# The RMSNorm of each 512-token tile, issued within the stage that produces the residual

## The chip, the cores and the metric

One Trainium2 chip, all eight cores. Each core runs the same program on one sequence of the batch of eight, with no traffic between cores. The metric is the device time of one execution in microseconds, that of the slowest core. Engines: PE multiplies matrices, ACT applies functions, DVE does elementwise work, POOL and SP here only issue transfers.

## What is computed

Four layers of a decoder trunk on x (8 x 2048 x 1024). The reference, cut to its skeleton:

```python
def rms_norm(x, g):
    xf = x.astype(jnp.float32)
    y = xf * lax.rsqrt(jnp.mean(xf * xf, axis=-1, keepdims=True) + EPS)
    return (y * g.astype(jnp.float32)).astype(x.dtype)

def reference(x, p, ...):
    for i in range(DEPTH):                      # DEPTH = 4
        h = rms_norm(x, norm_mix[i])
        x = x + mixer_block(h, ...)             # four branches, gates, then @ w_out
        h = rms_norm(x, norm_mlp[i])
        x = x + jnp.square(jax.nn.relu(h @ w_up[i])) @ w_down[i]
        h = rms_norm(x, norm_ple[i])
        x = x + (p[i] @ w_ple[i]) * jax.nn.sigmoid(h @ w_ple_gate[i])
    return rms_norm(x, norm_final)
```

So there are thirteen norms over the 1024 channels of each token: three in each layer and a final one.

## The kernel before

Data lie channel-major: 1024 channels are NJ = 8 blocks of 128 partitions, 2048 tokens are TT = 4 tiles of 512. The residual `xT` (float32) and the normed activations `hT` (bfloat16) stay in SBUF whole, each as 8 x 4 pieces (j, tt). Weights come in slabs through a ring of five, issued on POOL.

The program is a list of operations for each engine in the order in which the Python code emits them (`P.op`); each engine works through its list in that order, and a dependency on another engine becomes a wait on that engine's semaphore. Three rotations matter: eight PSUM banks (`next_bank`), two float32 scratch tiles TF (`next_tf`) and two bfloat16 tiles TB (`next_tb`). A rotation is a dependency too: an operation that writes a TF tile waits for the last reader of that tile.

`rmsnorm` (lines 212 to 236) does for each token tile tt in turn: eight squares on ACT into TB (L217), each summed over channels by a matmul with a matrix of ones on PE (L219), accumulated in one bank; the square root on ACT into TF (L222); the reciprocal on DVE in place (L224); eight multiplications on DVE into hT (L233; for the final norm into xT itself, L228). The text calls the squares with their matmuls a pass of PE, and the reciprocal with its eight multiplications a finishing pass of DVE.

Within a layer the steps run in the order of lines 599 to 601: `load_layer_params` (transfers of small parameters on POOL and SP, six DVE operations on them, of which L376 masks `wsm`, one matmul of `wsm` with ones on PE (L379), four DVE operations on `cst`), `rmsnorm`, four branches each followed by a merge, `out_proj`, `ffn`, `ple`. `ffn` and `ple` begin with their own `rmsnorm`.

The three stages that write the residual have the same outer form: for each pair jp of output blocks (four pairs), for each tile tt (four), for each of the two blocks j, one group of matmuls into a bank, then an addition into xT (j, tt). In `out_proj` (L533) and the down half of `ffn` (L559) a group is eight matmuls of 128x512 that read `M_sb`, and DVE's addition is all that follows. In `ple` a group is eight matmuls of the gate, which read hT, and two of the projection, then a sigmoid on ACT into a TF tile (L577), a multiplication on DVE (L579) and the addition (L581). After the last pair (jp = 3, j = 6 and 7) of a tile tt all eight blocks of that tile's residual are final.

Of the kernel before, what the change touches and what calls it, by code (L numbers as in the profile page):

```python
# [14 lines left out]
NJ = 8  # L15
TT = 4
# [8 lines left out]
V_NMIX, V_NMLP, V_NPLE = 0, 8, 16  # L25
V_CB, V_CLG, V_CLB, V_PS, V_GG, V_GB = 24, 28, 32, 36, 40, 44
V_SC, V_CW, V_NF = 48, 60, 184
# [55 lines left out]
def build_program(n_layers, first_layer=0, do_final=True, dbg_steps=None):  # L83
# [127 lines left out]

    def rmsnorm(l, gcol, final=False):
        for tt in range(TT):
            bank = next_bank()
            for j in range(NJ):
                tb = next_tb()
                P.op("act", lambda e, j=j, tt=tt, tb=tb: e.activation(out=TB[:, tb, :], in_=xT[:, j, ts(tt)], func=AF.Square),  # L217
                     reads=[("x", j, tt)], writes=[("TB", tb)])
                P.op("pe", lambda e, j=j, tb=tb, bank=bank: e.matmul(ps[bank][:], lhsT=ones[:], rhs=TB[:, tb, :], start=(j == 0), stop=(j == NJ - 1)),  # L219
                     reads=[("TB", tb), ("ones",)], writes=[("ps", bank)])  # L220
            tf = next_tf()
            P.op("act", lambda e, tf=tf, bank=bank: e.activation(out=TF[:, tf, :], in_=ps[bank][:], func=AF.Sqrt, scale=1.0 / D, bias=epsc[:, 0:1]),  # L222
                 reads=[("ps", bank), ("epsc",)], writes=[("TF", tf)])
            P.op("dve", lambda e, tf=tf: e.reciprocal(out=TF[:, tf, :], in_=TF[:, tf, :]),  # L224
                 reads=[("TF", tf)], writes=[("TF", tf)])
            for j in range(NJ):
                if final:
                    P.op("dve", lambda e, j=j, tt=tt, tf=tf: e.scalar_tensor_tensor(  # L228
                        out=xT[:, j, ts(tt)], in0=xT[:, j, ts(tt)], scalar=vcol(l, gcol + j), in1=TF[:, tf, :],
                        op0=ALU.mult, op1=ALU.mult),  # L230
                        reads=[("x", j, tt), ("TF", tf), ("vecs",)], writes=[("x", j, tt)])
                else:
                    P.op("dve", lambda e, j=j, tt=tt, tf=tf: e.scalar_tensor_tensor(  # L233
                        out=hT[:, j, ts(tt)], in0=xT[:, j, ts(tt)], scalar=vcol(l, gcol + j), in1=TF[:, tf, :],
                        op0=ALU.mult, op1=ALU.mult),
                        reads=[("x", j, tt), ("TF", tf), ("vecs",)], writes=[("h", j, tt)])
# [283 lines left out]
                P.op("dve", lambda e, tf=tf, bu=bu, g=g, tt=tt: e.tensor_tensor(out=G[:, g, gs(tt)], in0=ps[bu][:], in1=TF[:, tf, :], op=ALU.mult),  # L520
                     reads=[("ps", bu), ("TF", tf)], writes=[("G", g, tt)])

    def out_proj(l):
        for jp in range(NJ // 2):
            s, v = load_slab(w_out_d[l, :, jp * 256:jp * 256 + 256].rearrange("(kc p) j -> p kc j", p=128), 256)
            for tt, j in [(tt, j) for tt in range(TT) for j in (2 * jp, 2 * jp + 1)]:
                bank = next_bank()
                pairs = [(v[:, kc, (j % 2) * 128:(j % 2) * 128 + 128], Mb[:, kc, ts(tt)]) for kc in range(NJ)]
                rd = [("ring", s)]
                for kc in range(NJ):  # L530
                    rd += Mkeys_b(kc, tt)
                mm_group(ps[bank][:], pairs, rd, bank)
                P.op("dve", lambda e, bank=bank, j=j, tt=tt: e.tensor_tensor(out=xT[:, j, ts(tt)], in0=ps[bank][:], in1=xT[:, j, ts(tt)], op=ALU.add),  # L533
                     reads=[("ps", bank), ("x", j, tt)], writes=[("x", j, tt)])

    def ffn(l):
        rmsnorm(l, V_NMLP)
        for fb in range(4):
            for ocp in range(NJ // 2):
                c0 = fb * 1024 + ocp * 256  # L540
                s, v = load_slab(w_up_d[l, :, c0:c0 + 256].rearrange("(kc p) j -> p kc j", p=128), 256)
                for tt, oc in [(tt, oc) for tt in range(TT) for oc in (2 * ocp, 2 * ocp + 1)]:
                    bank = next_bank()
                    proj_group(v, s, (oc % 2) * 128, tt, bank)
                    tf = next_tf()
                    P.op("act", lambda e, tf=tf, bank=bank: e.activation(out=TF[:, tf, :], in_=ps[bank][:], func=AF.Relu),  # L546
                         reads=[("ps", bank)], writes=[("TF", tf)])
                    P.op("dve", lambda e, tf=tf, bank=bank, oc=oc, tt=tt: e.tensor_tensor(out=Mb[:, oc, ts(tt)], in0=ps[bank][:], in1=TF[:, tf, :], op=ALU.mult),  # L548
                         reads=[("ps", bank), ("TF", tf)], writes=Mkeys_b(oc, tt))
            for jp in range(NJ // 2):  # L550
                s, v = load_slab(w_dn_d[l, fb * 1024:(fb + 1) * 1024, jp * 256:jp * 256 + 256].rearrange("(kc p) j -> p kc j", p=128), 256)
                for tt, j in [(tt, j) for tt in range(TT) for j in (2 * jp, 2 * jp + 1)]:
                    bank = next_bank()
                    pairs = [(v[:, kc, (j % 2) * 128:(j % 2) * 128 + 128], Mb[:, kc, ts(tt)]) for kc in range(NJ)]
                    rd = [("ring", s)]
                    for kc in range(NJ):
                        rd += Mkeys_b(kc, tt)
                    mm_group(ps[bank][:], pairs, rd, bank)
                    P.op("dve", lambda e, bank=bank, j=j, tt=tt: e.tensor_tensor(out=xT[:, j, ts(tt)], in0=ps[bank][:], in1=xT[:, j, ts(tt)], op=ALU.add),  # L559
                         reads=[("ps", bank), ("x", j, tt)], writes=[("x", j, tt)])  # L560

    def ple(l):
        rmsnorm(l, V_NPLE)
        pv = Tb[:, 0:2 * S].rearrange("p (a b) -> p a b", b=S)
        P.op("pool", lambda e: e.dma_start(out=pv, in_=pT_d[l].rearrange("(kc p) t -> p kc t", p=128)),
             writes=Tkeys(0, 8192), dma="pT")
# [1 line left out]
        for jp in range(NJ // 2):  # L568
            sg, vg = load_slab(w_pg_d[l, :, jp * 256:jp * 256 + 256].rearrange("(kc p) j -> p kc j", p=128), 256)
            for tt, j in [(tt, j) for tt in range(TT) for j in (2 * jp, 2 * jp + 1)]:  # L570
                bgt = next_bank()
                bp = next_bank()
                proj_group(vg, sg, (j % 2) * 128, tt, bgt)
# [6 lines left out]
                     reads=[("ps", bp), ("TF", tf)], writes=[("TF", tf)])  # L580
                P.op("dve", lambda e, tf=tf, j=j, tt=tt: e.tensor_tensor(out=xT[:, j, ts(tt)], in0=xT[:, j, ts(tt)], in1=TF[:, tf, :], op=ALU.add),  # L581
                     reads=[("TF", tf), ("x", j, tt)], writes=[("x", j, tt)])

    def store_out():
        ov = out_d.rearrange("(j p) t -> p j t", p=128)
# [10 lines left out]
    load_x()  # L596
    for li in range(n_layers):
        l = first_layer + li
        steps = [lambda: load_layer_params(l), lambda: rmsnorm(l, V_NMIX), lambda: branch_A(l), lambda: merge(l, 0),
                 lambda: branch_B(l), lambda: merge(l, 1), lambda: branch_C(l), lambda: merge(l, 2),  # L600
                 lambda: branch_D(l), lambda: merge(l, 3), lambda: out_proj(l), lambda: ffn(l), lambda: ple(l)]
        for si, st in enumerate(steps):
            if dbg_steps is not None and si >= dbg_steps:
                break
            st()
    if do_final:
        rmsnorm(0, V_NF, final=True)
    store_out()

    sem_stack = contextlib.ExitStack()  # L610
# [127 lines left out]
```

How the kernel before makes its waits and increments, by code:

```python
    def emit(eng_name, e):  # L637
        waited = {}
        for o in P.ops[eng_name]:
            for d in o.deps:
                sem, val = d.sig
                key = id(sem)
                if waited.get(key, 0) < val:
                    e.wait_ge(sem, val)
                    waited[key] = val
            if o.fn is None:
                continue
            ins = o.fn(e)
            if o.sig is not None:
                if o.dma is not None:
                    ins.then_inc(o.sig[0], 16)
                else:
                    ins.then_inc(o.sig[0], 1)
```

## Time and profile before

| | us |
|---|---|
| runs of the kernel | 5923.85 and 6547.72 |
| their median | 6235.79 |
| the profiled execution, its own time | 5922.29 |
| span of its slowest core, first to last instruction | 5920.4 |
| spans of all eight cores | 5913.7 to 5920.4 |

| engine | busy us | share of the span |
|---|---|---|
| PE, matmuls | 5428.4 | 92% |
| DVE | 2665.6 | 45% |
| ACT | 1432.5 | 24% |
| POOL | 287.7 | 5% |

All rows are of one execution, on its slowest core. "L219" is line 219 of the kernel. A timeline row merges neighbouring instructions of one kind: start, duration from the first's start to the last's end, engine, line, operation, output<-inputs, xcount; in brackets how long the engine had stood idle before it and what released it. The granted clock is given as a share of 2.4 GHz, so that 0.50 is 1.2 GHz.

### The profile page before, as it was taken

Reading aid. Unit: us, or ns where it says so; the run is one execution under the profiler, and the core shown is the slowest. Engines: PE = TensorE matmul, PEld = TensorE weight load, DVE = VectorE, ACT = ScalarE, POOL = GpSimd, SP = SyncE. Lnnn points to the kernel's source line nnn. Section 1 sums busy time; section 2 is a strip of 40 time slices with the busy share of each in tenths; the row PEclk is TensorE's granted clock in tenths of the full one; section 3 lists DMA queues with packets and bytes.
Section 4 is the critical chain, followed back from the end, with each engine's and each line's share of the span. In section 5 each row is a group of like instructions: output and inputs, shape, how many; then the busy total and the mean of one; then the engine's idle time right before and its main releaser. Section 6 shows DMA issues by size and latency. Waiting matters only on the chain.

```text
span 5920.4 us, 74279 instructions; the slowest of 8 cores (5913.7 to 5920.4 us)
## 1 busy us (share of the span) xinstructions
PE 5428.4 (92%) x24788; PEld 2427.1 (41%) x24788; DVE 2665.6 (45%) x3857; ACT 1432.5 (24%) x2353; POOL 287.7 (5%) x342
## 2 busy tenths in 40 slices
PE   6799999999869999999896999999989699999996
PEld 2344543443324454344342445444434244534442
DVE  3224555346432355544633336544472333654446
ACT  2332212122232211221314221221141422122123
POOL 0000000000000000000000000000000000000000
PEclk9899999999879999999897999999989899999997
DMA  4022322231202223233110222223321022223331
GB/s 96 1 29 33 40 35 33 36 47 20 33 1 29 35 38 42 29 40 47 22 24 4 33 36 38 36 33 40 46 24 15 11 33 33 36 33 40 40 43 57
DMA packets 323569, 198.17 MB, mean 33 GB/s; under 512 B 6144, under 2 KB 318464, under 8 KB 321152
## 3 DMA queue, kind: packets, MB, share of 16 engines
q0 software_dynamic: 320032, 175.20, 23.5%
q1 hardware_dynamic: 3168, 18.23, 0.9%
q8 instruction: 210, 3.44, 0.2%
q14 instruction: 159, 1.30, 0.1%
HBM read 360.19 MB, written 8.39 MB: 62 GB/s over the span
## 4 chain that ended last, share of the span: by engine, by line
PE 84%; DVE 9%; ACT 4%; issue 2%; DMA 1%; DVEq 0%; SPq 0%; ACTq 0%
PE ps L189 76%; PE ps L277 7%; DVE hT_sb L233 3%; DVE TF_sb L224 2%; ACT TB_sb L217 1%; PE ps L219 1%; DVE LNR_sb L320 1%; DMA cst_sb<-bs 1%; ACT T_sb L302 1%; DVE T_sb L496 1%; DVE TF_sb L323 1%; DVE small_sb L488 1%; ACT T_sb L300 0%; DVE TF_sb L325 0%; ACT L327 0%
## 5 line engine op out<-in xcount | busy, mean ns | idle before, releaser
L189 PE MATMUL ps<-hT_sb,ring_sb 128*128 128x512 bf16 x12800 | 2949.8, 384 | 118.4 <-ACT TF_sb L352 45.4
L189 PEld LDWEIGHTS ps<-hT_sb,ring_sb 128*128 128x128 bf16 x12800 | 1259.3, 99 | 1660.7 <-issue 200.7
L189 PE MATMUL ps<-M_sb,ring_sb 128*128 128x512 bf16 x5120 | 1108.3, 379 | 0.0
L189 PEld LDWEIGHTS ps<-M_sb,ring_sb 128*128 128x128 bf16 x5120 | 501.0, 98 | 604.1
L546 ACT ACTIVATE TF_sb<-ps 128x512 f32<-128x512 f32 x512 | 305.7, 597 | 1262.3 <-PE ps L189 1203.6
L559 DVE TENSOR_TENSOR xT_sb<-ps,xT_sb 128x512 f32<-128x512 f32 x512 | 354.2, 692 | 517.7 <-PE ps L189 517.7
L548 DVE TENSOR_TENSOR M_sb<-ps,TF_sb 128x512 bf16<-128x512 f32 x512 | 353.1, 692 | 508.1 <-ACT TF_sb L546 507.8
L352 ACT ACTIVATE TF_sb<-ps 128x512 f32<-128x512 f32 x512 | 305.3, 597 | 978.5 <-PE ps L189 971.2
L189 PE MATMUL ps<-G_sb,ring_sb 128*128 128x512 bf16 x2048 | 531.6, 382 | 0.0
L358 DVE TENSOR_TENSOR TF_sb<-ps,TF_sb 128x512 f32<-128x512 f32 x384 | 265.7, 692 | 498.7 <-PE ps L189 464.9
L277 PE MATMUL ps<-G_sb,diag_sb 128*128 128x512 bf16 x1984 | 431.9, 380 | 8.7 <-DVE diag_sb L266 8.7
L217 ACT ACTIVATE TB_sb<-xT_sb 128x512 bf16<-128x512 f32 x416 | 240.2, 621 | 507.1 <-PE ps L219 460.6
L219 PE MATMUL ps<-TB_sb,ones_sb 128*128 128x512 bf16 x416 | 213.1, 548 | 148.2 <-ACT TB_sb L217 131.7
L189 PEld LDWEIGHTS ps<-G_sb,ring_sb 128*128 128x128 bf16 x2048 | 201.8, 99 | 246.1 <-issue 7.8
L277 PEld LDWEIGHTS ps<-G_sb,diag_sb 128*128 128x128 bf16 x1984 | 192.5, 97 | 248.1 <-issue 12.9
L360 DVE TENSOR_TENSOR M_sb<-M_sb,TF_sb 128x512 bf16<-128x512 bf16 x384 | 266.0, 693 | 40.6 <-DVE TF_sb L358 0.9
L233 DVE SCALAR_TENSOR_TENSOR hT_sb<-xT_sb,vecs_sb,TF_sb 128x512 bf16<-128x512 f32 x384 | 258.7, 745 | 5.0
L180 POOL DMA_DIRECT2D ring_sb<-w_in x128 | 112.5, 884 | 2575.6 <-PE ps L189 2575.1
L266 DVE TENSOR_TENSOR diag_sb<-ident_sb,vecs_sb 128x1024 bf16<-128x1024 bf16 x64 | 75.9, 1191 | 314.7 <-PE ps L277 314.7
L224 DVE RECIPROCAL TF_sb<-TF_sb 128x512 f32<-128x512 f32 x52 | 174.0, 3347 | 65.1 <-ACT TF_sb L222 65.1
L355 DVE TENSOR_TENSOR M_sb<-ps,TF_sb 128x512 bf16<-128x512 f32 x128 | 87.9, 691 | 227.5 <-PE ps L189 214.0
L219 PEld LDWEIGHTS ps<-TB_sb,ones_sb 128*128 128x128 bf16 x416 | 42.9, 103 | 315.8 <-issue 313.7
(98 smaller groups left out, 2332.6 us busy)
## 6 DMA issues: line engine op xcount, KB each, us to landing
ring_sb<-w_in POOLq DMA_DIRECT2D x128, 512.0 KB, 7.8
ring_sb<-w_up POOLq DMA_DIRECT2D x64, 512.0 KB, 5.7
ring_sb<-w_down POOLq DMA_DIRECT2D x64, 512.0 KB, 5.9
ring_sb<-w_branch POOLq DMA_DIRECT2D x32, 512.0 KB, 5.6
xT_sb<-xT SPq DMA_DIRECT2D x8, 1024.0 KB, 21.3
ring_sb<-w_out POOLq DMA_DIRECT2D x16, 512.0 KB, 6.1
ring_sb<-w_ple_gate POOLq DMA_DIRECT2D x16, 512.0 KB, 5.9
outT<-xT_sb SPq DMA_DIRECT2D x8, 1024.0 KB, 12.0
```

What stands on the lines that cost most here:

```text
L189: ins = e.matmul(out_ap, lhsT=l, rhs=r, start=(i == 0), stop=(i == n - 1))
L217: P.op("act", lambda e, j=j, tt=tt, tb=tb: e.activation(out=TB[:, tb, :], in_=xT[:, j, ts(tt)], func=AF.Square), reads=[("x", j, tt)], wri ...
L219: P.op("pe", lambda e, j=j, tb=tb, bank=bank: e.matmul(ps[bank][:], lhsT=ones[:], rhs=TB[:, tb, :], start=(j == 0), stop=(j == NJ - 1)), r ...
L224: P.op("dve", lambda e, tf=tf: e.reciprocal(out=TF[:, tf, :], in_=TF[:, tf, :]), reads=[("TF", tf)], writes=[("TF", tf)])
L233: P.op("dve", lambda e, j=j, tt=tt, tf=tf: e.scalar_tensor_tensor(out=hT[:, j, ts(tt)], in0=xT[:, j, ts(tt)], scalar=vcol(l, gcol + j), in ...
L277: ins = e.matmul(ps[banks[tt]][:], lhsT=DG[:, half, i, :], rhs=G[:, c, c0:c0 + TW], start=(k == 0), stop=(k == 30))
L352: P.op("act", lambda e, tf=tf, b=bgt: e.activation(out=TF[:, tf, :], in_=ps[b][:], func=AF.Sigmoid), reads=[("ps", bgt)], writes=[("TF", tf)])
L358: P.op("dve", lambda e, tf=tf, b=bz: e.tensor_tensor(out=TF[:, tf, :], in0=ps[b][:], in1=TF[:, tf, :], op=ALU.mult), reads=[("ps", bz), (" ...
L360: P.op("dve", lambda e, tf=tf, j=j, tt=tt: e.tensor_tensor(out=Mb[:, j, ts(tt)], in0=Mb[:, j, ts(tt)], in1=TF[:, tf, :], op=ALU.add), read ...
L546: P.op("act", lambda e, tf=tf, bank=bank: e.activation(out=TF[:, tf, :], in_=ps[bank][:], func=AF.Relu), reads=[("ps", bank)], writes=[("T ...
L548: P.op("dve", lambda e, tf=tf, bank=bank, oc=oc, tt=tt: e.tensor_tensor(out=Mb[:, oc, ts(tt)], in0=ps[bank][:], in1=TF[:, tf, :], op=ALU.m ...
L559: P.op("dve", lambda e, bank=bank, j=j, tt=tt: e.tensor_tensor(out=xT[:, j, ts(tt)], in0=ps[bank][:], in1=xT[:, j, ts(tt)], op=ALU.add), r ...
```

## The change

`rmsnorm`'s body becomes `norm_tt`, for one token tile. `out_proj`, `ffn` and `ple` take a hook that is called in the last pair of blocks, before the first group of each tile from the second on, and once after the last group. The hook for tile index tt runs the norm of tile tt - 1, and for the last index that of tile 3 too. Called with tt - 1 from within the loop, it emits nothing before tile 1's groups, the norm of tile 0 before the groups of tile 2, the norm of tile 1 before those of tile 3, and the norms of tiles 2 and 3 after the last group. `ffn` and `ple` lose their own `rmsnorm`; `ple` of layer l runs the mixer norm of layer l + 1, ahead of that layer's `load_layer_params`, or the final norm in the last layer. Only the first layer's mixer norm stays where it was.

```diff
     def rmsnorm(l, gcol, final=False):
         for tt in range(TT):
+            norm_tt(l, gcol, tt, final)
+
+    def norm_hook(l, gcol, final=False):
+        def hook(tt):
+            if tt >= 1:
+                norm_tt(l, gcol, tt - 1, final)
+            if tt == TT - 1:
+                norm_tt(l, gcol, TT - 1, final)
+        return hook
+
+    def norm_tt(l, gcol, tt, final=False):
+        if True:
             bank = next_bank()
...
-    def out_proj(l):
+    def out_proj(l, hook=None):
         for jp in range(NJ // 2):
...
             for tt, j in [(tt, j) for tt in range(TT) for j in (2 * jp, 2 * jp + 1)]:
+                if hook is not None and jp == NJ // 2 - 1 and j == 2 * jp and tt >= 1:
+                    hook(tt - 1)
                 bank = next_bank()
...
-
-    def ffn(l):
-        rmsnorm(l, V_NMLP)
+        if hook is not None:
+            hook(TT - 1)
+
+    def ffn(l, hook=None):
...
+                    if hook is not None and fb == 3 and jp == NJ // 2 - 1 and j == 2 * jp and tt >= 1:
+                        hook(tt - 1)
...
-
-    def ple(l):
-        rmsnorm(l, V_NPLE)
+        if hook is not None:
+            hook(TT - 1)
+
+    def ple(l, hook=None):
...
+                if hook is not None and jp == NJ // 2 - 1 and j == 2 * jp and tt >= 1:
+                    hook(tt - 1)
                 bgt = next_bank()
                 bp = next_bank()
...
+        if hook is not None:
+            hook(TT - 1)
...
-        steps = [lambda: load_layer_params(l), lambda: rmsnorm(l, V_NMIX), lambda: branch_A(l), lambda: merge(l, 0),
+        last = (li == n_layers - 1)
+        if last:
+            nxt = norm_hook(0, V_NF, final=True) if do_final else None
+        else:
+            nxt = norm_hook(l + 1, V_NMIX)
+        steps = [lambda: load_layer_params(l), lambda: (rmsnorm(l, V_NMIX) if li == 0 else None), lambda: branch_A(l), lambda: merge(l, 0),
                  lambda: branch_B(l), lambda: merge(l, 1), lambda: branch_C(l), lambda: merge(l, 2),
-                 lambda: branch_D(l), lambda: merge(l, 3), lambda: out_proj(l), lambda: ffn(l), lambda: ple(l)]
+                 lambda: branch_D(l), lambda: merge(l, 3), lambda: out_proj(l, norm_hook(l, V_NMLP)),
+                 lambda: ffn(l, norm_hook(l, V_NPLE)), lambda: ple(l, nxt)]
...
-    if do_final:
-        rmsnorm(0, V_NF, final=True)
     store_out()
```

## Rows read from the trace of the kernel before

**Rows 1.** The page: the span, and PE's busy us (share) xinstructions.
```profile
span 5920.4 us, 74279 instructions; the slowest of 8 cores (5913.7 to 5920.4 us)
...
PE 5428.4 (92%) x24788; PEld 2427.1 (41%) x24788; DVE 2665.6 (45%) x3857; ACT 1432.5 (24%) x2353; POOL 287.7 (5%) x342
```

**Rows 2.** The page: the chain that ended last, shares by line.
```profile
PE ps L189 76%; PE ps L277 7%; DVE hT_sb L233 3%; DVE TF_sb L224 2%; ACT TB_sb L217 1%; PE ps L219 1%; DVE LNR_sb L320 1%; DMA cst_sb<-bs 1%; ACT T_sb L302 1%; DVE T_sb L496 1%; DVE TF_sb L323 1%; DVE small_sb L488 1%; ACT T_sb L300 0%; DVE TF_sb L325 0%; ACT L327 0%
```

**Rows 3.** Groups: line engine op out<-in xcount | busy us, mean ns | idle before.
```profile
L233 DVE SCALAR_TENSOR_TENSOR hT_sb<-xT_sb,vecs_sb,TF_sb 128x512 bf16<-128x512 f32 x384 | 258.7, 745 | 5.0
...
L224 DVE RECIPROCAL TF_sb<-TF_sb 128x512 f32<-128x512 f32 x52 | 174.0, 3347 | 65.1 <-ACT TF_sb L222 65.1
...
L222 ACT ACT_TABLE_LOAD x8 | 10.3, 1283 | 6.0 <-PE ps L219 6.0
```

**Rows 4.** Timeline, out_proj to MLP, layer 2: start us, us, engine line op xcount [idle].
```profile
2371.71 0.59 PE L219 MATMUL ps<-TB_sb,ones_sb 128*128 128x512 bf16 x2
...
2371.98 0.69 DVE L533 TENSOR_TENSOR xT_sb<-ps,xT_sb 128x512 f32<-128x512 f32 x1 [1.04 <-PE ps L189]
...
2375.45 0.90 PE L219 MATMUL ps<-TB_sb,ones_sb 128*128 128x512 bf16 x2 [0.35 <-ACT TB_sb L217]
...
2378.51 3.35 DVE L224 RECIPROCAL TF_sb<-TF_sb 128x512 f32<-128x512 f32 x1 [5.84 <-ACT TF_sb L222]
...
2399.07 12.94 PE L189 MATMUL ps<-hT_sb,ring_sb 128*128 128x512 bf16 x48 [0.39 <-issue]
...
2408.23 5.39 DVE L233 SCALAR_TENSOR_TENSOR hT_sb<-xT_sb,vecs_sb,TF_sb 128x512 bf16<-128x512 f32 x8
...
2413.77 11.60 PE L189 MATMUL ps<-hT_sb,ring_sb 128*128 128x512 bf16 x53 [1.76 <-DVE hT_sb L233]
```

**Rows 5.** Timeline, MLP to PLE, layer 2.
```profile
2845.43 0.59 PE L219 MATMUL ps<-TB_sb,ones_sb 128*128 128x512 bf16 x2
...
2850.95 3.35 DVE L224 RECIPROCAL TF_sb<-TF_sb 128x512 f32<-128x512 f32 x1 [4.56 <-ACT TF_sb L222]
...
2880.67 5.39 DVE L233 SCALAR_TENSOR_TENSOR hT_sb<-xT_sb,vecs_sb,TF_sb 128x512 bf16<-128x512 f32 x8
...
2886.21 0.60 ACT L577 ACTIVATE TF_sb<-ps 128x512 f32<-128x512 f32 x1 [6.88 <-DVE hT_sb L233]
...
2886.81 0.59 PE L189 MATMUL ps<-T_sb,ring_sb 128*128 128x512 bf16 x2 [2.90 <-DVE TF_sb L579]
```

**Rows 6.** Timeline, PLE of layer 2 to branch A of layer 3.
```profile
2945.08 0.59 PE L189 MATMUL ps<-T_sb,ring_sb 128*128 128x512 bf16 x2
...
2946.91 0.69 DVE L581 TENSOR_TENSOR xT_sb<-xT_sb,TF_sb 128x512 f32<-128x512 f32 x1
...
2948.97 0.38 PE L379 MATMUL ps<-wsm_sb,ones_sb 128*128 128x512 bf16 x1 [3.30 <-DVE wsm_sb L376]
...
2956.69 1.14 ACT L217 ACTIVATE TB_sb<-xT_sb 128x512 bf16<-128x512 f32 x2
...
2963.02 0.69 ACT L222 ACTIVATE TF_sb<-ps,eps_sb 128x512 f32<-128x512 f32 x1 [0.83 <-PE ps L219]
...
2977.17 57.22 PE L189 MATMUL ps<-hT_sb,ring_sb 128*128 128x512 bf16 x256 [0.42 <-issue]
```

**Rows 7.** Timeline, last PLE to the final norm.
```profile
5857.05 0.59 PE L189 MATMUL ps<-T_sb,ring_sb 128*128 128x512 bf16 x2
...
5857.81 5.01 ACT L217 ACTIVATE TB_sb<-xT_sb 128x512 bf16<-128x512 f32 x8
...
5865.72 3.35 DVE L224 RECIPROCAL TF_sb<-TF_sb 128x512 f32<-128x512 f32 x1 [6.15 <-ACT TF_sb L222]
...
5895.45 5.39 DVE L228 SCALAR_TENSOR_TENSOR xT_sb<-xT_sb,vecs_sb,TF_sb 128x512 f32<-128x512 f32 x8
```

**Rows 8.** Windows of rows 4's stretch; the figure after POOL is the granted clock.
```profile
2374.00:2376.40 2.40, 1.50 (x4) 0.38 (x4) 0.00 (x0) 1.73 (x4) 0.00 (x0) 1.00 0.98 119
...
2376.40:2379.00 2.60, 0.00 (x0) 0.00 (x0) 0.49 (x1) 2.56 (x4) 0.00 (x0) 0.56 0.69 92
...
2399.00:2403.00 4.00, 3.93 (x10) 1.45 (x11) 3.90 (x7) 0.46 (x1) 0.00 (x0) 0.50 0.01 4
...
2405.00:2412.00 7.00, 7.00 (x33) 2.98 (x31) 6.90 (x7) 0.60 (x1) 0.00 (x0) 1.00 0.00 0
```

## The prediction

> **What bounds the kernel now.** I read the page's busy shares first, then the chain of waits, then the groups of instructions, and last the timeline of each kind of stage boundary. PE is busy 92% of the span [rows 1] and 76% of the chain is the projection matmuls of L189; the norm holds about 7%: L233 3%, L224 2%, L217 and L219 1% each [rows 2]. So the change can only move a small share, and what it moves lies in twelve stretches: four ahead of the MLP, four ahead of the PLE, three ahead of a next layer's mixer, and the final norm.
>
> What sets the end differs between them. Ahead of the MLP, PE ends its last out_proj matmul and starts the first ones-matmul of the norm at 2371.71; DVE's first reciprocal starts 6.80 us later, and the last finishing pass ends at 2408.23 + 5.39 = 2413.62. PE has done three tiles of the MLP by then and waits; at 2413.77 it goes on [rows 4]. DVE runs without a gap from 2378.51 to 2413.62, 35.1 us, so DVE sets the end. Ahead of the PLE it is the same: reciprocal 5.52 us after PE's start, finishing done at 2886.06, PE held until 2886.81 [rows 5]. One finishing pass (reciprocal and eight multiplications) is (2886.06 - 2850.95) / 4 = 8.78 us, which agrees with the groups: 3.35 us a reciprocal, eight overlapped multiplications 5.39 [rows 3, 5].
>
> Ahead of the mixer it is PE: from the end of the PLE's last matmul, 2945.67, PE goes through one matmul of the layer parameters and four norm passes and starts branch A at 2977.17, 31.5 us later, and from there runs 256 matmuls without a pause [rows 6]. DVE is still finishing tiles then, ahead of PE's need. The later norm passes run at 1.2 GHz, a granted clock of 0.50: it falls in the 2.6 us in which PE idles after the first pass, is still 0.50 in the next stage's first matmuls, and 1.00 again from 2405 on [rows 8].
>
> **The change, part by part.** No instruction is added or dropped except table loads; the norm has no DMA, and the order on the POOL and SP queues stays as it is, since the parameter transfers that now come after it wait for nothing that it writes. What moves is its place in the in-order queues of PE, ACT and DVE. By the loop, the hook runs tile 0's norm only ahead of group (tt 2, j 6), tile 1's ahead of (tt 3, j 6), and tiles 2 and 3 after the last group. I count t from PE's end of group (tt 1, j 7).
>
> *MLP and PLE boundaries, eight.* The group is 0.69 + 1.04 = 1.73 us on PE [rows 4], so before, four groups (6.9 us) pass first, the first reciprocal is at 6.9 + 6.8 = 13.7 and the last pass ends at 48.8. After, the reciprocal is at 6.8 and DVE has four passes (35.1) and the four residual additions at 0.69 that now stand between them (2.8): the end is 44.7. The gain is 6.9 - 2.8 = 4.15 us. It holds if PE feeds DVE in time: PE's pass takes 4.64 us (2371.71 to 2376.35 [rows 4]), so tile 1's sums are there at 4.64 + 3.46 + 4.64 = 12.7 and its square root about 0.8 later, and DVE wants it at 6.8 + 8.8 + 1.4 = 17.0. That cover of 3.5 us hides PE's stalls in the pass. If PE runs the passes and half of each pair of groups at 1.2 GHz, a pair takes some 5.2 us and a pass 6.3 [rows 6]: tile 1's root is ready at 4.64 + 5.2 + 6.3 + 0.8 = 16.9, still in time, tile 2's at 28.4 where DVE wants it at 27.2, and 1.2 us of the gain go. So the bounds are 3.0 and 4.15; I take the upper one, since the first pass of a boundary ends at full clock [rows 8] and full groups follow it at once. The following stage's relu or sigmoid work on DVE queues behind tile 3 as before. PLE: 6.9 - 2.8 again. Eight times 4.15 is -33.2 us.
>
> *PLE to mixer, three.* Here the stage uses the same two TF buffers as the norm. Group (2, 6) takes the one and (2, 7) the one that holds tile 0's reciprocals, so sigmoid (2, 7) waits for tile 0's last finishing multiplication; such a wait is in the trace (ACT L577, 6.88 us, released by DVE hT L233 [rows 5]). Queued behind that sigmoid on ACT are the squares of tile 1, and behind those PE's pass and DVE's next reciprocal. The chain: first reciprocal 8.08 after PE's end (5865.72 - 5857.64 [rows 7], the same switch of tables from sigmoid to root); pass to 16.86; sigmoid 0.15 later [rows 5] for 0.60: 17.6; from the first square to the root 6.33 (2956.69 to 2963.02 [rows 6], at 1.2 GHz, since PE idles ahead of it), a table load 1.28 [rows 3] and the root with its handover 0.8: reciprocal at 26.0, DVE idle for over 6 us; pass to 34.8; the same once more for tile 2: 43.9; two passes: 61.5. Then what the reordering adds: load_layer_params comes after all four norms, so its DVE operations stand behind tile 3, and its one matmul, which waits for wsm, stands on PE ahead of branch A. That handover is 2948.97 - 2947.60 = 1.4 [rows 6] and the matmul 0.4: branch A starts at 63.3. Before, it started at 4 x 2.16 + 31.5 = 40.1 (a PLE group is ten matmuls, 10/8 of 1.73). So 23.2 us are lost, three times: +69.6. Bounds: passes at full clock take 0.5 less each (5857.81 is the first square of one; two of them: 22.2), and one more pair of DVE operations (1.4) exposed per tile gives 26.0.
>
> *Final norm.* Before, the last multiplication ends 5900.84 - 5857.64 = 43.2 after the last group [rows 7], at 51.8; after, at 61.5. The stores follow alike. +9.7.
>
> Tables: before, a mixer boundary has one load for the root and one for branch A's sigmoid; after, root and sigmoid alternate and there are four more. The root's is on the chain: the first reciprocal comes 6.80 us after PE's start with a load and 5.52 without, 1.28 apart [rows 4, 5]. The Trainium skill, page "ScalarE: Activation LUTs", section "What ACT_TABLE_LOAD costs", gives about 2.66 us per switch, 1.28 of load and 1.38 of drain, and its rules for authors say to do all the work of one table set before changing it, which speaks against this change. By that figure the two extra switches on each chain would add an estimated 2 x 1.38 us at four boundaries, 11 us, and the sum would be 5979; by the rows it is 5968. The rows show the load alone, where ACT had idled before it.
>
> Sum: -33.2 + 69.6 + 9.7 = +46. The profiled execution took 5922.3 us (span 5920.4 [rows 1] and 1.9 around it): 5968. It lies beside the shorter of the two runs (5923.85); the median 6235.79 is the middle of that and 6547.72, and my numbers are for executions like the profiled one.
>
> **Rivals.**
> (B) The two serial waits at the PLE boundary don't bind, and DVE runs as in the other stages: 8.08 + 35.1 + eight operations at 0.69 is 48.7, branch A at 50.5 (+10.4, three times), the final norm -3.1. Sum -33.2 + 31.1 - 3.1 = -5: 5917. For it speaks that I read the buffer order from the code; against it the wait in [rows 5].
> (C) Slower: PE's clock. The starved passes put PE at 1.2 GHz [rows 8], and groups (2, ...) and (3, ...) run there, 3.46 us more for each pair. Worked through all at 1.2 GHz, roots arrive late twice, the last pass ends at 49.4 where 44.7 was, 4.7 more in eight stages: +38, 6006. To pass 2% (6041) the next stages would also have to keep the low clock for 35 us more in all, 14 matmuls at each boundary. Against it: the MLP's matmuls begin at 2399.07 at 0.50 and run at 1.00 by 2405, some eleven of them slow [rows 4, 8]. The Trainium skill, "TensorE: Matmul & The Clock Gate", section "HAM oscillation — how this bites in real kernels", tells of just this: bursts between waits, each starting at the slow clock. By that rule it is (C), 6006.
> (D) The overlap works as meant everywhere: 4.15 in eight stages, 3 at the end, and branch A released by PE's own passes, at most some 11 us earlier at three boundaries (31.5 less four passes of some 5 each): -69, 5853. Even this is -1.2%. Against it: the parameter matmul behind DVE.
>
> **How the numbers follow.** The forecast has 0.76, B 0.10, C 0.10 (half of it beyond 2%), D 0.04. About 2% is what a measurement of this kernel can tell from no change. The forecast's own range, from the bounds -24 to -33, +67 to +78 and +9 to +12, is +43 to +66, with some 0.15% of scatter (the cores differ by 6.7 us [rows 1]) 5955 to 5995. To hold 8 in 10 it reaches down to B: 5912 to 6000. Faster by over 2%: 0.02; within 2%: 0.92; slower: 0.06.
>
> **What would show it.** In the profile after: the step from MLP or PLE norm's first reciprocal to its last multiplication about 38 us with two pairs of additions inside; at the PLE's end two gaps of DVE of some 6 us, released by the root; the sigmoids of the last PLE groups waiting on the multiplications into hT; the parameter matmul waiting over 25 us for wsm; and, for C, the granted clock in the 32 matmuls of the groups between the passes. I am wrong if tile 1's squares start before sigmoid (2, 7), if branch A starts within 45 us of t = 0, or if PE, not DVE, ends the MLP boundary.

## The result, and the profile after

The kernel after took 5971.18 us in the median of its runs, the kernel before 5927.26 us on the same chip. Over comparable runs the ratio is 1.0078, with a 95% interval of 1.0065 to 1.0091: 0.8% slower, and clearly so. (Both kernels also have executions in which one die or both run at a lower granted clock, some per cent longer; the ratio leaves them out.) The profiled execution of after took 5971.19 us.

The line numbers move by 12 in `rmsnorm` and by up to 20 behind it: L217, L219, L222, L224 and L233 of before are L229, L231, L234, L236 and L245 of after; the parameter matmul L379 is L391, the sigmoid L577 is L597.

The page, first the span and PE, then the chain by line. Shares are as in [rows 1, 2]: PE's matmuls are as many as before and take 10 us less in sum, and the 49 us that the span has grown hardly show in shares rounded to a per cent.

```profile
span 5969.6 us, 74081 instructions; the slowest of 8 cores (5965.1 to 5969.6 us)
...
PE 5418.4 (91%) x24788; PEld 2431.2 (41%) x24788; DVE 2662.6 (45%) x3857; ACT 1453.9 (24%) x2369; POOL 287.7 (5%) x342
...
PE ps L189 75%; PE ps L289 7%; DVE hT_sb L245 3%; DVE TF_sb L236 2%; PE ps L231 1%; ACT TB_sb L229 1%; DVE LNR_sb L332 1%; DMA xT_sb<-xT 1%; ACT T_sb L314 1%; DVE TF_sb L335 1%; ACT T_sb L312 0%; DVE TF_sb L337 0%; ACT L330 0%; ACT L339 0%; DVE T_sb L508 0%
```

The groups show it better; columns as in [rows 3].

```profile
L245 DVE SCALAR_TENSOR_TENSOR hT_sb<-xT_sb,vecs_sb,TF_sb 128x512 bf16<-128x512 f32 x384 | 258.7, 746 | 5.0
...
L236 DVE RECIPROCAL TF_sb<-TF_sb 128x512 f32<-128x512 f32 x52 | 174.1, 3347 | 118.2 <-ACT TF_sb L234 118.2
...
L234 ACT ACT_TABLE_LOAD x16 | 20.5, 1283 | 12.4 <-PE ps L231 12.4
...
L597 ACT ACT_TABLE_LOAD x12 | 15.4, 1283 | 32.8 <-DVE hT_sb L245 22.1 <-PE ps L189 10.7
```

The waits: who waits for whom, us in total, times, the longest.

```profile
DVE TF_sb L236 <- ACT TF_sb L234: 118.2, 20, 6.6
...
PE ps L391 <- DVE wsm_sb L388: 59.7, 4, 21.8
```

The 384 multiplications and 52 reciprocals take what they took, 258.7 and 174.1 us. What has grown is the idle time ahead of the reciprocals, from 65.1 [rows 3] to 118.2 us, all of it waiting for the root, and the table loads have grown from 8 to 16 for the root and from 4 to 12 for the sigmoid. PE now waits 59.7 us for the masked `wsm`, where it waited 32.6; 21.8 and 22.7 us of these fall at the start of the kernel, so that the three later waits have grown from 9.9 to 37.9 us. So DVE does the same work and waits longer for ACT. The timelines say where.

**out_proj to MLP, layer 2** (answers to [rows 4]): t = 0 is 2380.77, PE's end of group (tt 1, j 7).

```profile
2380.77 0.59 PE L231 MATMUL ps<-TB_sb,ones_sb 128*128 128x512 bf16 x2
...
2387.57 3.35 DVE L236 RECIPROCAL TF_sb<-TF_sb 128x512 f32<-128x512 f32 x1 [5.84 <-ACT TF_sb L234]
...
2396.33 1.28 DVE L547 TENSOR_TENSOR xT_sb<-ps,xT_sb 128x512 f32<-128x512 f32 x2
2397.53 3.35 DVE L236 RECIPROCAL TF_sb<-TF_sb 128x512 f32<-128x512 f32 x1
...
2419.69 5.39 DVE L245 SCALAR_TENSOR_TENSOR hT_sb<-xT_sb,vecs_sb,TF_sb 128x512 bf16<-128x512 f32 x8
...
2425.23 7.03 PE L189 MATMUL ps<-hT_sb,ring_sb 128*128 128x512 bf16 x24 [3.06 <-DVE hT_sb L245]
```

The first reciprocal starts at t = 6.80, the residual additions of a tile stand between two finishing passes as a pair of 1.28 us, which delay the next reciprocal by 1.20, and DVE is never idle: PE goes on at t = 44.46. Before, it went on at 2413.77 - 2371.71 + 6.92 = 48.98 [rows 4]. The gain is 4.52 us. At the PLE of the same layer (answers to [rows 5]):

```profile
2851.67 0.59 PE L231 MATMUL ps<-TB_sb,ones_sb 128*128 128x512 bf16 x2
...
2895.45 0.59 PE L189 MATMUL ps<-T_sb,ring_sb 128*128 128x512 bf16 x2 [2.47 <-DVE TF_sb L599]
```

From 2851.67 to PE's release at 2895.45 it is 43.78, where [rows 5] give 2886.81 - 2845.43 + 6.92 = 48.30: again 4.52. Read in the same way, all eight boundaries of the profiled cores gain 4.2 to 4.8 us, 36.3 in sum.

**PLE to mixer, layer 1 to 2** (answers to [rows 6]); PE's matmul of 1473.77 ends at t = 0, 1474.36.

```profile
1473.77 0.59 PE L189 MATMUL ps<-T_sb,ring_sb 128*128 128x512 bf16 x2
...
1482.78 3.35 DVE L236 RECIPROCAL TF_sb<-TF_sb 128x512 f32<-128x512 f32 x1 [6.49 <-ACT TF_sb L234]
...
1486.24 5.39 DVE L245 SCALAR_TENSOR_TENSOR hT_sb<-xT_sb,vecs_sb,TF_sb 128x512 bf16<-128x512 f32 x8
...
1491.78 0.60 ACT L597 ACTIVATE TF_sb<-ps 128x512 f32<-128x512 f32 x1 [5.77 <-DVE hT_sb L245]
1492.27 1.14 ACT L229 ACTIVATE TB_sb<-xT_sb 128x512 bf16<-128x512 f32 x2
...
1498.73 1.28 ACT L234 ACT_TABLE_LOAD   x1 [0.81 <-PE ps L231]
...
1500.81 3.35 DVE L236 RECIPROCAL TF_sb<-TF_sb 128x512 f32<-128x512 f32 x1 [6.39 <-ACT TF_sb L234]
...
1518.81 3.35 DVE L236 RECIPROCAL TF_sb<-TF_sb 128x512 f32<-128x512 f32 x1 [6.36 <-ACT TF_sb L234]
...
1531.03 5.39 DVE L245 SCALAR_TENSOR_TENSOR hT_sb<-xT_sb,vecs_sb,TF_sb 128x512 bf16<-128x512 f32 x8
...
1537.51 0.58 PE L391 MATMUL ps<-wsm_sb,ones_sb 128*128 128x512 bf16 x1 [12.66 <-DVE wsm_sb L388]
...
1537.89 7.38 PE L189 MATMUL ps<-hT_sb,ring_sb 128*128 128x512 bf16 x23
```

Follow one turn. The multiplications of 1486.24 read tile 0's reciprocals, which lie in a TF tile. The sigmoid of 1491.78 needs that tile and waits for them (5.77, released by DVE hT_sb). On ACT the squares of the next tile stand behind it (1492.27), then the sums, the table (1498.73) and the root; DVE's next reciprocal starts at 1500.81 after 6.39 us of idle time. The turn takes 18.0 us and comes twice. Then tile 3's multiplications end at t = 62.06, the six parameter operations of DVE follow, PE's parameter matmul waits 12.66 us for the last of them, and branch A starts at t = 63.53. At the other two boundaries it starts at 63.2 and 63.5. Before, the three were at 40.5, 40.1 and 39.8, by the 31.9, 31.5 and 31.2 us from the last PLE matmul and 8.64 for four groups. Mean loss: 23.2 us.

**Final norm** (answers to [rows 7]); t = 0 is 5887.81.

```profile
5887.22 0.59 PE L189 MATMUL ps<-T_sb,ring_sb 128*128 128x512 bf16 x2
...
5913.94 3.35 DVE L236 RECIPROCAL TF_sb<-TF_sb 128x512 f32<-128x512 f32 x1 [6.35 <-ACT TF_sb L234]
...
5931.94 3.35 DVE L236 RECIPROCAL TF_sb<-TF_sb 128x512 f32<-128x512 f32 x1 [6.36 <-ACT TF_sb L234]
...
5944.15 5.39 DVE L240 SCALAR_TENSOR_TENSOR xT_sb<-xT_sb,vecs_sb,TF_sb 128x512 f32<-128x512 f32 x8
```

The same two gaps of 6.35 us, and the last multiplication ends at t = 61.73 where it was 51.84: 9.9 us lost.

### The profile page after: what moved, and what is told of

The parts are those of the page before. It is cut to its first block, busy times and chain, and to the rows that moved or that the text cites. A ratio compares the mean times of both kernels' runs of the same rounds, so it can differ in the third digit from the quotient of the medians.

```text
span 5969.6 us, 74081 instructions; the slowest of 8 cores (5965.1 to 5969.6 us)
## 1 busy us (share of the span) xinstructions
PE 5418.4 (91%) x24788; PEld 2431.2 (41%) x24788; DVE 2662.6 (45%) x3857; ACT 1453.9 (24%) x2369; POOL 287.7 (5%) x342
## 4 chain that ended last, share of the span: by engine, by line
PE 84%; DVE 9%; ACT 4%; issue 2%; DMA 1%; DVEq 0%; SPq 0%; ACTq 0%
PE ps L189 75%; PE ps L289 7%; DVE hT_sb L245 3%; DVE TF_sb L236 2%; PE ps L231 1%; ACT TB_sb L229 1%; DVE LNR_sb L332 1%; DMA xT_sb<-xT 1%; ACT T_sb L314 1%; DVE TF_sb L335 1%; ACT T_sb L312 0%; DVE TF_sb L337 0%; ACT L330 0%; ACT L339 0%; DVE T_sb L508 0%
## 5 line engine op out<-in xcount | busy, mean ns | idle before, releaser
L229 ACT ACTIVATE TB_sb<-xT_sb 128x512 bf16<-128x512 f32 x416 | 241.3, 622 | 464.4 <-PE ps L231 408.4
L231 PE MATMUL ps<-TB_sb,ones_sb 128*128 128x512 bf16 x416 | 188.3, 477 | 176.8 <-ACT TB_sb L229 109.2
L289 PEld LDWEIGHTS ps<-G_sb,diag_sb 128*128 128x128 bf16 x1984 | 192.5, 97 | 248.1 <-issue 12.8
L245 DVE SCALAR_TENSOR_TENSOR hT_sb<-xT_sb,vecs_sb,TF_sb 128x512 bf16<-128x512 f32 x384 | 258.7, 746 | 5.0
L236 DVE RECIPROCAL TF_sb<-TF_sb 128x512 f32<-128x512 f32 x52 | 174.1, 3347 | 118.2 <-ACT TF_sb L234 118.2
L231 PEld LDWEIGHTS ps<-TB_sb,ones_sb 128*128 128x128 bf16 x416 | 41.6, 100 | 321.0 <-issue 315.5
```

The costliest lines, as they stand in the source:

```text
L289: ins = e.matmul(ps[banks[tt]][:], lhsT=DG[:, half, i, :], rhs=G[:, c, c0:c0 + TW], start=(k == 0), stop=(k == 30))
```

## Experiments

What each run is compared with is before (5920 to 5928 us in comparable runs on every chip) and after (5970 to 5971). (In brackets is the number by which the expectations name a run.) Theory: the loss lies at the four PLE boundaries and has two parts, the TF tile that the norm shares with the sigmoid, and the parameter work that now stands behind all four norms; the eight other boundaries gain. The rivals were that PE's clock, or the table loads, cost the time.

**1 (e1). The hooks in `out_proj` and `ffn` alone.** 

```diff
-    lambda: branch_D(l), lambda: merge(l, 3), ..., lambda: ple(l, nxt)]
+    lambda: branch_D(l), lambda: merge(l, 3), ..., lambda: ple(l)]
+    if do_final:
+        rmsnorm(0, V_NF, final=True)
```

(and the mixer norm of every layer again behind `load_layer_params`)

> The change in out_proj and ffn alone; the PLE, the parameters and the mixer and final norms stand as in the kernel before. My theory: the eight MLP and PLE boundaries each gain 4.5 us (four groups' 6.9 less four additions at 0.6), and at the four MLP boundaries 1.7 us go back because PE, held about 3 us instead of 1.8, starts the next tile at 1.2 GHz: 8 x -4.5 + 4 x 1.7 = -29, so about 5895, 0.5% under the kernel before. Rival, the clock in the groups between the passes takes the gain: about 5924, no change.

Measured: 5889.3 and 5889.6 us, ratio 0.9942 (0.9914 to 0.9971), 6 us under its forecast. So the half of the change that gains does gain, 33 us by the spans (5887.4 to 5920.4), where 8 x 4.52 = 36.2 stood to be had, and the PLE hooks alone cost 82 us. The forecast's +79 for them (69.6 + 9.7) is confirmed by a run that differs in nothing else.

**2 (e2). The next layer's parameters loaded within the PLE**, transfers and the six DVE operations ahead of the third pair of blocks, the matmul and the four operations on `cst` (`finish_layer_params`) ahead of the fourth.

```diff
         for jp in range(NJ // 2):
+            if nl is not None and jp == 2:
+                load_layer_params(nl)
+            if nl is not None and jp == 3:
+                finish_layer_params(nl)
```

> The changed kernel with the next layer's parameters loaded and worked out within the PLE, ahead of its last block pair, so that PE's matmul of them no longer stands behind the norm. Theory: branch A starts as PE's fourth pass ends, at about 51 us after the group of tile 1 instead of 63.5, three times 12.6: -38, about 5933. Rival, only the scratch tile's wait counts and branch A then waits for DVE's last tile anyway: 5971, no change. The final norm keeps its loss of 10.

Measured: 5930.4 to 5932.3 us in four executions and 5999.5 in a fifth, ratio 1.0036 (0.9993 to 1.0078). Branch A starts at t = 52.3, 50.0 and 50.4: 37.5 us earlier in all than in after, and the total is 40 us lower.

**3 (e3). Roots and reciprocals of the norm in two other scratch tiles**, `LNM` and `LNR`, which are free at that time; the parameters stay where after has them.

```diff
-            tf = next_tf()
-            P.op("act", ... out=TF[:, tf, :], in_=ps[bank][:], func=AF.Sqrt ...
+            tf = next_rs()
+            R, rk = ((LNM, ("LNM",)), (LNR, ("LNR",)))[tf]
+            P.op("act", ... out=R[:], in_=ps[bank][:], func=AF.Sqrt ...
```

> The changed kernel with the norm's roots in two tiles of their own (the layer norm's, free at that time) instead of the two TF tiles; order, table loads and parameters as in the changed kernel. Theory: sigmoids of the last PLE groups no longer wait for a finishing pass, DVE runs without the two gaps of 6.3 us, 12.3 us less at four places: -49, about 5922. Rival, the switches of ACT's tables make the loss: as many loads as before, so no change, 5971. Rival, the parameters make it all: the final norm would not move, and 5971.

Measured: 5917.5 to 5919.1 us, ratio 0.9990 (0.9975 to 1.0004). Timeline of run 3, layer 1 to 2:

```profile
1494.71 3.35 DVE L242 RECIPROCAL LNR_sb<-LNR_sb 128x512 f32<-128x512 f32 x1 [0.42 <-ACT LNR_sb L240]
...
1506.28 3.35 DVE L242 RECIPROCAL LNM_sb<-LNM_sb 128x512 f32<-128x512 f32 x1
...
1524.97 0.58 PE L397 MATMUL ps<-wsm_sb,ones_sb 128*128 128x512 bf16 x1 [14.00 <-DVE wsm_sb L394]
```

The gaps of 6.4 us ahead of the reciprocals have shrunk to 0.42 and nothing; the parameter matmul still waits, 14.00 us. Branch A starts at t = 50.8, 50.7 and 51.3, 37.4 us earlier in all, and the final norm's last multiplication at 49.3 instead of 61.7. The table loads are as many as in after, 16 and 12, so it wasn't they that cost these 52 us.

**4 (e4). Both together.** Edits 2 and 3.

> Own root tiles and early parameters together. Theory: PE's fourth pass ends about 38 us after the group of tile 1, bound by ACT's squares behind the residual of tile 3, and branch A starts at about 39 where the kernel before has 40; the final norm ends 2.5 us sooner than before. 3 x -25 and -12 on the changed kernel's 5971: about 5884, 0.7% under the kernel before. Rival, DVE's finishing passes hold branch A's first groups (both TF tiles are free, but DVE is not): branch A's first tile waits for banks and some 8 us of each of the three gains are lost, about 5908.

Measured: 5889.6 and 5889.9 us, the cores' spans from 5868 to 5888: a miss by 6. With both parts gone branch A should have started at PE's end of its fourth pass, t = 37.7. It started at 45.6, 40.5 and 40.3. Two rows of the timeline of run 4:

```profile
1495.97 4.38 POOL L185 DMA_DIRECT2D ring_sb<-w_in  x5 [99.12 <-PE ps L194]
...
1517.68 12.52 PE L194 MATMUL ps<-hT_sb,ring_sb 128*128 128x512 bf16 x46 [7.96 <-DMA ring_sb<-w_in]
```

and a row of its waits (total, times, longest):

```profile
PE ps L194 <- DMA ring_sb<-w_in: 14.6, 3, 8.0
```

A third wait, which had been hidden under the other two: branch A's weights. POOL issues `w_in` into the ring only when PE has done with the slab in that slot (99.12 us of waiting), and `w_ple`, which is read until the last PLE group, holds one of five slots. The three waits are 14.6 us together.

**5 (e8). `w_ple` out of the ring**, into a part of G that is free during the PLE; otherwise run 4.

```diff
-        sp_, vp = load_slab(w_ple_d[l].rearrange("(kc p) j -> p kc j", p=128), 1024)
+        vp = G[:, 0:2, GP:GP + 1024]
+        P.op("pool", lambda e: e.dma_start(out=vp, in_=w_ple_d[l].rearrange(...)), writes=gk, dma="wple")
```

> As e4_both (own root tiles, early parameters; about 5890), with w_ple loaded into G, which is free at that time, instead of a ring slot. In e4_both branch A was ready 38 us after tile 1's group, but waited 8.0 us for its w_in slabs: their slots were freed only by the end of the PLE, because w_ple's slot is the next in turn and is read to the end. Theory: the slabs then load during the PLE, branch A starts at 38: three times -7.6, 5867. Rival: branch A's first groups are held by DVE's finishing passes or by banks instead, 5890.

Measured: 5873.1 to 5874.8 us, ratio 0.9912 (0.9888 to 0.9936): 15 us less than run 4, as much as the three waits. Timeline of run 5:

```profile
1465.47 0.88 POOL L185 DMA_DIRECT2D ring_sb<-w_in  x1 [16.39 <-PE ps L194]
...
1510.34 19.88 PE L194 MATMUL ps<-hT_sb,ring_sb 128*128 128x512 bf16 x89
```

The first `w_in` is issued at 1465.47, before t = 0 (1474.20), and branch A starts at t = 36.1, 4.4 us earlier than in before; at the other two boundaries it is 36.4 and 37.7, 3.7 and 2.2 us earlier. Placing the norm within the PLE is thus a gain of 2 to 4 us a boundary, once the three things that it ran into are out of its way. The run's forecast, 5867, was 6 to 8 us too low.

**6 (e5). Each tile's norm one tile sooner**, on the kernel of run 1: the hook called for tile tt - 1 runs the norm of that tile, not of the one before.

```diff
         def hook(tt):
-            if tt >= 1:
-                norm_tt(l, gcol, tt - 1, final)
-            if tt == TT - 1:
-                norm_tt(l, gcol, TT - 1, final)
+            norm_tt(l, gcol, tt, final)
```

> The change in out_proj and ffn alone (as e1_ple_plain, 5889), with each tile's norm one tile sooner: tile 0's ahead of tile 1's groups, and only tile 3's after the last group. By the rule that the gain is the groups passed less the additions put between: 10.4 less 3.6 is 6.8 instead of 4.5, eight times 2.3: 5871. My theory says otherwise: tile 3's residual additions then stand on DVE behind three finishing passes instead of two, its last two squares, PE's sums and the root come after them with nothing of DVE to cover them, some 3 us; the boundary ends 0.7 us later than in e1: 5895.

Measured: 5932.05 us in one comparable run, 43 us more than run 1 and 37 more than its forecast. Timeline of out_proj to MLP, layer 2:

```profile
2378.59 1.28 DVE L544 TENSOR_TENSOR xT_sb<-ps,xT_sb 128x512 f32<-128x512 f32 x2
2379.48 1.23 ACT L226 ACTIVATE TB_sb<-xT_sb 128x512 bf16<-128x512 f32 x2 [5.66 <-DVE xT_sb L544]
...
2382.33 3.35 DVE L233 RECIPROCAL TF_sb<-TF_sb 128x512 f32<-128x512 f32 x1 [2.45 <-ACT TF_sb L231]
...
2410.77 5.39 DVE L242 SCALAR_TENSOR_TENSOR hT_sb<-xT_sb,vecs_sb,TF_sb 128x512 bf16<-128x512 f32 x8
```

Now the last squares of a tile wait for its last addition (5.66 us, released by DVE xT_sb), and that addition stands on DVE behind the finishing pass of the tile before. DVE then idles 2.45 us ahead of three of the four reciprocals. I had expected that once, at the boundary's end. The last multiplication ends at t = 49.7 where run 1 has 44.3 (t = 0 lies two groups, 3.46 us, behind the start of the first pass at 2363.03), and eight times 5.4 are the 43 us. The lag of one tile that the change has is what keeps a finished pass in stock.

**7 (e6) and 8 (e11). Before, with `load_layer_params` behind the mixer norm** in layers 2 to 4; nothing else changed.

```diff
-        steps = [lambda: load_layer_params(l), lambda: rmsnorm(l, V_NMIX), ...
+        steps = [lambda: (load_layer_params(l), rmsnorm(l, V_NMIX)) if li == 0
+                 else (rmsnorm(l, V_NMIX), load_layer_params(l)), lambda: None, ...
```

> The kernel before, with load_layer_params after the mixer norm in layers 2 to 4 and nothing interleaved. Theory: PE's matmul of wsm stands on PE ahead of branch A and waits until DVE has finished tile 3, 46.3 us after the PLE's last group, so branch A starts at 48.1 instead of 31.5: three times 16.6, +50, 5974. Rival: PE does other work meanwhile or the wait is made up later in branch A, which then needs no cover: 5924.

Run 7 is read on its cores 4 to 7, whose mean granted clock of 0.943 is that of before; they spanned 5951.4 to 5960.5 us against 5914 to 5920. Timeline of core 4:

```profile
1486.30 0.59 PE L189 MATMUL ps<-T_sb,ring_sb 128*128 128x512 bf16 x2
...
1530.82 0.59 PE L379 MATMUL ps<-wsm_sb,ones_sb 128*128 128x512 bf16 x1 [16.05 <-DVE wsm_sb L376]
...
1531.19 1.49 PE L189 MATMUL ps<-hT_sb,ring_sb 128*128 128x512 bf16 x3
```

From the last PLE matmul's end to branch A it takes 44.3 us, where before has 31.2 to 31.9 at its three boundaries (31.5 in [rows 6]): some 12.8 at each, 38 in all. I had sized it larger because I left out that the 3.3 us in which PE waits for `wsm` ahead of the norm [rows 6] go away. It was run again with that in the sum:

> e6_params_last once more, for a time of the whole execution: there the cores 4 to 7 spent 5951 to 5960 us where the kernel before has 5914 to 5920, and branch A began 44.3 us after the PLE's last group (31.5 before). Three times 12.8 is 38: 5963. The first expectation (5974) left out that the 3.3 us in which PE waits for wsm ahead of the norm fall away.

Measured: 5965.94 us in one comparable run, 41 more than before. So the order of parameters and norm costs about as much without any interleaving (41 us) as it costs in after (40 us, run 2).

**9 (e9). Run 1 with twelve useless matmuls** on tile 2 ahead of the MLP's first group of tile 3, which keep PE busy while it waits for DVE there.

```diff
+                    if fb == 0 and ocp == 0 and tt == 3 and oc == 0:
+                        mm_group(ps[bank][:], [(v[:, i % NJ, 0:128], hT[:, i % NJ, ts(2)]) for i in range(12)],
+                                 [("ring", s)] + hkeys(2), bank)
                     proj_group(v, s, (oc % 2) * 128, tt, bank)
```

> As e1_ple_plain (5889), with twelve matmuls of no use (2.6 us) on PE ahead of the MLP's first group of tile 3, into the bank that this group then overwrites. PE idles 3.0 to 3.4 us there; in e1 two of four such restarts ran at a granted clock of 0.63 for the next 3.7 us, in the changed kernel three of four, before one of four. Theory: the idle time lowers the clock at some restarts, and without it all four run at 1.00: about 1.7 us each, 5886. Rival: the low clock comes from the passes before it, or the matmuls cost as much as they save: 5889 or more.

Measured: 5887.3 to 5889.4 us, ratio 0.9937 (0.9919 to 0.9954). What led to it is this stretch of after, where the MLP's tile 3 begins. Windows: from and to, length, busy time of PE, PEld, DVE, ACT and POOL with their instructions, granted clock.

```profile
2425.20:2428.00 2.80, 2.77 (x10) 1.20 (x11) 2.31 (x4) 2.39 (x4) 0.00 (x0) 0.73 0.00 0
2428.00:2432.00 4.00, 4.00 (x16) 1.57 (x14) 2.73 (x5) 1.79 (x3) 0.87 (x1) 0.76 0.00 0
```

The same stretch of before:

```profile
2413.77:2417.00 3.23, 3.23 (x15) 1.46 (x16) 2.74 (x5) 2.54 (x5) 0.00 (x0) 1.00 0.00 0
```


In after PE had been idle for 3.06 us when it goes on, and the granted clock is 0.73 there; in before it had been idle for 1.76 and has 1.00. Over 8 cores and 4 layers, the granted clock, read over the 3.7 us from PE's restart at tile 3, is either 0.58 to 0.68, with 11 or 12 matmuls started, or 1.00, with 18. It is the low one in 8 of 32 cases before, 23 in after, 16 in run 1 and 25 in run 5. Filled, it is 0 of 31, and PE waits 0.8 us instead of 3.4. The restart in the timeline of run 9:

```profile
2399.34 12.89 PE L189 MATMUL ps<-hT_sb,ring_sb 128*128 128x512 bf16 x58 [0.77 <-DVE hT_sb L245]
```

and in that of run 1:

```profile
2399.92 12.42 PE L189 MATMUL ps<-hT_sb,ring_sb 128*128 128x512 bf16 x49 [3.39 <-DVE hT_sb L245]
```

58 matmuls in 12.89 us are 222 ns each, 49 in 12.42 are 253: a slow restart costs some 1.5 us. But the whole kernel is only about 1 us shorter than run 1, where 16 slow restarts in 32, two a core, should give some 3.

The PLE takes the rest back. Measure each layer's MLP stretch, from DVE's first addition of out_proj's last pair of blocks to the end of the MLP's 17th multiplication, and its PLE stretch, from the first addition of the MLP's last pair to the end of the PLE's 16th addition. In run 1 the MLP stretch is 70.0 to 70.2 us in the 16 cases with a fast restart, and there the PLE stretch is 76.1 to 76.9; in the 16 with a slow one it is 71.7 to 71.9, and the PLE stretch 74.6 to 75.0. The sum is 146.3 to 146.9 either way. In run 9 the MLP stretch is 70.0 or 70.1 in 31 of 32 cases, but PE's restart at the PLE's tile 3 is now the slow one in 26 of 32, where it was in 16, and the sum is 146.3 in the mean where run 1 has 146.6. That restart in layer 2, first run 1, then run 9:

```profile
2870.14 0.59 PE L189 MATMUL ps<-T_sb,ring_sb 128*128 128x512 bf16 x2 [2.63 <-DVE TF_sb L599]
2870.57 1.89 PE L189 MATMUL ps<-hT_sb,ring_sb 128*128 128x512 bf16 x8
...
2867.88 0.60 PE L189 MATMUL ps<-T_sb,ring_sb 128*128 128x512 bf16 x2 [4.04 <-DVE TF_sb L602]
2868.31 3.58 PE L189 MATMUL ps<-hT_sb,ring_sb 128*128 128x512 bf16 x8
```

Eight matmuls take 1.89 us there in run 1 and 3.58 in run 9. The filling moves the slow restart from one stage to the next, and little of it is saved.

**10 (e10). Runs 5 and 9 together.**

> e8_ring_free (5874) with the twelve filling matmuls of e9_filled. In e8 all four restarts of PE at tile 3 of the MLP ran at a granted clock of 0.59 to 0.66 for the next 3.7 us. Theory: none does now, 1.7 us less each: 5868. Rival, as the filled kernel without e8's changes showed (5888.5 against 5889.5): filling gives under 1 us in all, 5873.

Measured: 5872.6 to 5873.2 us in four executions and 5906.2 in a fifth, the profiled one; ratio 0.9913 (0.9890 to 0.9935). That is the forecast of the rival that said that the filling adds under 1 us to run 5. Against before it saves 52 us.

The two parts and their third, in one table: t of branch A at the three boundaries, and the time.

| kernel | branch A | us |
|---|---|---|
| before | 40.5, 40.1, 39.8 | 5920 to 5928 |
| after | 63.5, 63.2, 63.5 | 5970 to 5971 |
| parameters early (2) | 52.3, 50.0, 50.4 | 5930 to 5932 |
| own roots (3) | 50.8, 50.7, 51.3 | 5918 to 5919 |
| both (4) | 45.6, 40.5, 40.3 | 5890 |
| both, `w_ple` out of the ring (5) | 36.1, 36.4, 37.7 | 5873 to 5875 |

## Why the prediction was right in its sum and wrong in its verdict

**The step that failed** is the sentence "About 2% is what a measurement of this kernel can tell from no change". The interval measured is 0.13% to either side, so that +0.78% is a plain loss. The text had the evidence: it allowed 0.15% of scatter, from cores that differ by 6.7 us [rows 1], and gave +43 to +66 us as the forecast's own range, 0.7 to 1.1%. By its own numbers the forecast was "slower", and 0.76 of the chance should have stood there, not in "within 2%". 5968 us was 3 us from the median of 5971.18, and the range of 5912 to 6000 held it. That it came so close is in part luck: a gain that was 3 us too small in the sum stood against some 3 us of slow restarts and 4.6 us further on in the layer (below), which the sum had at nothing.

**The terms.**

| term | forecast | measured |
|---|---|---|
| MLP and PLE, eight | 8 x -4.15 = -33.2 | 8 x -4.52 = -36.2 |
| PLE to mixer, three | 3 x 23.2 = +69.6 | 63.2 to 63.5 less 39.8 to 40.5: +69.7 |
| final norm | +9.7 | +9.9 |
| slow restarts at the MLP's tile 3 | (in rival C) | two more on the profiled core, some 3 |
| sum | +46 | +46.4, against 49.2 between the spans |

*MLP and PLE: right in mechanism, the addition mis-sized.* I took each addition at 0.69; a pair overlaps and delays the next reciprocal by 1.20, not 1.38. So 2.4 us for two pairs, not 2.8, and the gain is 4.5. That PE feeds DVE in time held: a pair of groups took 3.6 us at a granted clock of 1.00 and 4.8 at 2393.34, at 0.74, and in both cases the root was there before DVE asked for it. Run 1 confirms the term alone.

*The mixer boundary: right step by step.* Reciprocals were forecast at 26.0 and 43.9 and came at 26.45 and 44.45, branch A at 63.3 and came at 63.5. Runs 2 and 3 split it: without the parameters' order 12.5 us a boundary go away, without the shared tile 12.4. Taken together, and with the ring out of the way (run 5), 26.7 go, 3.4 more than the loss: that is what the interleaving gains there. One sign was wrong: I named over 25 us of waiting for `wsm` on PE, and it was 12.66, because PE's own fourth pass ended late (1524.85). It changes nothing at the end, since the matmul waits for DVE either way.

*The tables.* The row of 1498.73 has the load, 1.28 us, and the root starts 0.02 us after it; the load itself follows the last sum within 0.1 us of its arrival. The Trainium skill, page "ScalarE: Activation LUTs", section "What ACT_TABLE_LOAD costs", adds 1.38 us of drain to a switch; no row here shows it, ACT having been idle ahead of the load, and the measurement decides. Its 11 us of extra loss did not come.

*The rivals.* B fell: both serial waits bind, as the releasers in the timeline say and run 3 shows by taking them away. D fell by the same rows, though run 5 shows that it was only prevented: with the three waits gone the boundary gains. C was right in kind and wrong in size. The Trainium skill, "TensorE: Matmul & The Clock Gate", section "HAM oscillation — how this bites in real kernels", describes such slow restarts; the trace has them, at granted 0.73 and 0.76, but in 23 of 32 cases and not in all, and each costs some 1.5 us and not 4.7 in eight stages. In the groups between the passes the clock was 1.00 for the first pair and fell in the second, to 0.74, under DVE's cover. Over the whole span of the profiled core the mean granted clock is 0.950 in after and 0.943 in before, so the loss as a whole is not one of PE's clock.

**The rest, and what stays open.** Cut both profiled executions at the same operations of DVE: the 49.2 us are -15.1 in the four MLP stretches, -19.6 in the four of the PLE, +69.1 from the PLE's last pair to branch C in three layers, +10.4 at the end, -0.3 before the first branch C, and +4.6 from branch C to the last pair of out_proj, which no term holds (+3.4 in the mean of the eight cores). In layers 3 and 4 most of that comes at the start of branch D, 1.7 and 1.4 us. Layer 3, first before, then after:

```profile
3663.91 1.89 PE L189 MATMUL ps<-hT_sb,ring_sb 128*128 128x512 bf16 x8 [0.23 <-DVE G_sb L520]
...
3695.43 2.79 PE L189 MATMUL ps<-hT_sb,ring_sb 128*128 128x512 bf16 x8 [1.07 <-DVE G_sb L532]
```

The next group takes 2.50 us in after, where before has 1.89; the granted clock is 0.66 from 3695 to 3699 and 0.83 up to 3701, against 0.94 and 1.00 in before, from 3663 to 3667 and up to 3669. So PE is at the low clock there for longer than in before, in a stage that the change doesn't touch. Runs 1 to 4 have 1.7 to 3.0 us less than after in this stretch, in the mean of their cores, and are 2 to 6 us shorter than after less what their boundaries give. Why a given restart is slow in one kernel and fast in another stays open.

## What to carry over

When a block of work is moved into the tail of the stage before, write down for every engine what now stands behind it in order, and for each rotating scratch tile who takes it next: here the moved norm gained 4.5 us at each of eight places and lost 10 to 23 at each of four others, where the next sigmoid needed the tile that the norm held and the parameter work came to stand behind it. Remove one such wait and look again: the third, a weight slab held back by a long-lived neighbour in the ring, showed only when the first two were gone. And a lag of one tile is worth keeping; without it the producer has nothing in stock while DVE finishes.

## What I had not expected of the hardware

PE's restart at the MLP's tile 3, after 1.7 to 3.6 us of idle time, is slow in some cases and fast in others under the same program: 8 of 32 before, 23 of 32 after, none of 31 where PE was kept busy. And the time of the whole kernel hardly follows it: 16 slow restarts fewer there gave about 1 us, since PE's restart at the PLE was slow in 26 of 32 cases in place of 16.

Two back-to-back additions of 128x512 take 1.28 us on DVE where one takes 0.69, so that a pair costs less than the sum of two single durations.
